# RMSNorm sums of squares: tiles added on GpSimd ahead of a single TensorE matmul

## The edit

The eight squares of norms A, B, F and R are added tile on tile before TensorE sees them. ScalarE writes the first square into the float32 tile that later holds the reciprocal root; GpSimd adds the other seven one after the other (steps `acA`, `acB`, `acF`, `acR`), the last add writing bf16; one matmul adds over the partitions. Norm C stays as it was. The times of many steps in `program_order` are set anew.

```diff
 # program_order
-        put(0.8 * k + 2.5, "ssA", 0, k)
+        if k:
+            put(0.8 * k + 1.2, "acA", 0, k)
...
                 if i >= 56:
-                    put(end + 0.05, "sqF", s, i - 56)
-                    put(end + 3.6, "ssF", s, i - 56)
+                    put(end + 0.55, "sqF", s, i - 56)
+                    if i > 56:
+                        put(end + 0.55, "acF", s, i - 56)
+                    if i == 63:
+                        put(end + 3.6 + 1.5, "ssF", s, 0)
...
-                put(u + 9.6, "hst", c, i)
+                put(u + 13.6, "hst", c, i)
                 put(u + 8.5, "y", c, i)
                 put(u + 10.3, "sqR", c, i)
-                put(u + 12.8, "ssR", c, i)
+                if i:
+                    put(u + 12.5, "acR", c, i)
                 if i == 7:
-                    put(u + 12.7, "rsR", c, 0)
+                    put(u + 12.7 + 1.5, "ssR", c, 0)
+                    put(u + 12.7 + 2.0, "rsR", c, 0)
                     for j in range(8):
                         put(u + 15.1 + 0.8 * j, "ysR", c, j)
                     if c + 1 < NC:
                         for k in range(8):
                             put(end + 9.3 + 1.7 * k, "sqA", c + 1, k)
-                            put(end + 11.5 + 1.7 * k, "ssA", c + 1, k)
-                        put(end + 26.0, "rsA", c + 1, 0)
+                            if k:
+                                put(end + 12.0 + 1.7 * k, "acA", c + 1, k)
+                        put(end + 26.0 + 1.5, "ssA", c + 1, 0)
+                        put(end + 26.0 + 2.0, "rsA", c + 1, 0)
...
                 put(end + 1.1, "sqB", c, i)
-                put(end + 2.6, "ssB", c, i)
+                if i:
+                    put(end + 0.6, "acB", c, i)
...
 # TensorE
-                def add_square(bank, kind, c, i):
-                    n = SQ_NO[kind, c, i]
-                    e.wait_ge(a_sq, n + 1)
-                    e.matmul(bank[:], lhsT=mean1024[:], rhs=sq[n % NSQ][:], start=(i == 0), stop=(i == 7)).then_inc(p_ss, 1)
+                def add_partitions(bank, kind, c):
+                    n = SQ_NO["ac" + kind[2:], c, 7]
+                    e.wait_ge(g_ac, n + 1)
+                    e.matmul(bank[:], lhsT=mean1024[:], rhs=sq[n % NSQ][:], start=True, stop=True).then_inc(p_ss, 1)
 # ScalarE: the first square goes to the tile of the root, the others to sq
+                        if i == 0:
+                            e.wait_ge(v_ysC, 4 * c + 4)
+                            act(rsB[:], X[c % 3][:, i, :], AF.Square).then_inc(a_sqB0, 1)
+                        else:
+                            square(kind, c, i, X[c % 3][:, i, :])
...
 # GpSimd
+                    elif kind in ("acA", "acB", "acF", "acR"):
+                        n = SQ_NO[kind, c, i]
+                        total = {"A": rsA, "B": rsB, "F": rsF, "R": rsR}[kind[2]]
+                        if i == 1:
+                            e.wait_ge({"A": a_sqA0, "B": a_sqB0, "F": a_sqF0, "R": a_sqR0}[kind[2]], c + 1)
+                        else:
+                            e.wait_ge(g_ac, SQ_NO[kind, c, i - 1] + 1)
+                        e.wait_ge(a_sq, n + 1)
+                        out = sq[n % NSQ] if i == 7 else total
+                        e.tensor_tensor(out=out[:], in0=total[:], in1=sq[n % NSQ][:], op=ALU.add).then_inc(g_ac, 1)
```

More of the change, by code:

```diff
@@ L103, in program_order @@
         put(0.8 * k, "sqA", 0, k)
-        put(0.8 * k + 2.5, "ssA", 0, k)
+        if k:
+            put(0.8 * k + 1.2, "acA", 0, k)
         put(9.5 + 0.8 * k, "hnA", 0, k)
         gelu_unit(18.0 + 1.8 * k, 0, k)
-    put(9.0, "rsA", 0, 0)
+    put(8.6, "ssA", 0, 0)
+    put(9.6, "rsA", 0, 0)
     for n in range(NMIX):
@@ L133, in program_order @@
                         if 2 <= pos // 4 <= NMLP:
-                            put(end + 12.3, "keepW", 0, pos // 4 - 1)
+                            put(end + 11.8, "keepW", 0, pos // 4 - 1)
             if kind == "W":
@@ L142, in program_order @@
                 if i >= 56:
-                    put(end + 0.05, "sqF", s, i - 56)
-                    put(end + 3.6, "ssF", s, i - 56)
+                    put(end + 0.55, "sqF", s, i - 56)
[3 more added lines that the diff above has]
+                        put(end + 3.6 + 1.5, "ssF", s, 0)
                 if i % 16 in MLP_NEXT:
-                    put(end + 0.1, "ldW", s, i)
+                    put(end + 5.05, "ldW", s, i)
                     for k in MLP_NEXT[i % 16]:
@@ L149, in program_order @@
                         if s == 0 and n < 16:
-                            put(end + 9.0, "keepW", 0, n)
+                            put(end + 9.2, "keepW", 0, n)
             elif kind == "gel":
@@ L153, in program_order @@
             elif kind == "xr":
-                put(end - 1.0, "pre", c, i)
-                put(end + 0.2, "xh", c, i)
+                put(end - 3.2, "pre", c, i)
+                put(end + 0.05, "xh", c, i)
                 put(end + 1.2, "his", c, i)
@@ L162, in program_order @@
                 put(u + 0.05, "ln1", c, i)
-                put(u + 1.8, "exp2", c, i)
-                put(u + 3.4, "ln2", c, i)
+                put(u + 2.3, "exp2", c, i)
+                put(u + 2.9, "ln2", c, i)
                 put(u + 4.1, "st1", c, i)
-                put(u + 5.6, "exp3", c, i)
+                put(u + 6.1, "exp3", c, i)
                 put(u + 5.4, "st2", c, i)
-                put(u + 9.6, "hst", c, i)
+                put(u + 13.6, "hst", c, i)
                 put(u + 8.5, "y", c, i)
                 put(u + 10.3, "sqR", c, i)
-                put(u + 12.8, "ssR", c, i)
+                if i:
+                    put(u + 12.5, "acR", c, i)
                 if i == 7:
-                    put(u + 12.7, "rsR", c, 0)
+                    put(u + 12.7 + 1.5, "ssR", c, 0)
+                    put(u + 12.7 + 2.0, "rsR", c, 0)
                     for j in range(8):
@@ L189, in program_order @@
                 put(end + 2.5, "cy", c, i)
-                put(end + 3.4, "csq", c, i)
+                put(end + 3.7, "csq", c, i)
                 if i == 3:
-                    put(end + 4.8, "ssC", c, 0)
+                    put(end + 5.1, "ssC", c, 0)
                     put(end + 5.8, "rsC", c, 0)
@@ L197, in program_order @@
                 put(end - COST["wo"], "wo", c, i)
-                put(end + 0.2, "woe", c, i)
+                put(end + 0.7, "woe", c, i)
                 put(end + 1.1, "sqB", c, i)
-                put(end + 2.6, "ssB", c, i)
+                if i:
+                    put(end + 0.6, "acB", c, i)
                 if c + 1 < NC:
@@ L204, in program_order @@
                     put(end + 0.1, "ldO", c, 0)
-                    put(end + 4.0, "rsB", c, 0)
+                    put(end + 4.0 + 1.5, "ssB", c, 0)
+                    put(end + 4.0 + 2.0, "rsB", c, 0)
                     for k in range(8):
@@ L209, in program_order @@
         if s >= 0:
-            put(base + 4.0, "rsF", s, 0)
+            put(base + 4.0 + 1.5, "rsF", s, 0)
             for k in range(8):
-                put(base + 5.6 + 0.9 * k, "fin", s, k)
+                put(base + 5.4 + 0.9 * k, "fin", s, k)
                 if k % 2:
-                    put(base + 6.6 + 0.9 * k, "store", s, k // 2)
+                    put(base + 6.4 + 0.9 * k, "store", s, k // 2)
         for m in range(4):
@@ L225 @@
 PLAN = program_order()
-SQUARES = {"sqA": "ssA", "sqB": "ssB", "sqF": "ssF", "sqR": "ssR"}
-SQ_NO = {(SQUARES[kind], c, i): n for n, (kind, c, i) in enumerate(p for p in PLAN if p[0] in SQUARES)}
-assert list(SQ_NO) == [p for p in PLAN if p[0] in SQUARES.values()]
+SQ_NO = {("ac" + kind[2:], c, i): n for n, (kind, c, i) in enumerate(p for p in PLAN if p[0] in ("sqA", "sqB", "sqF", "sqR") and p[2])}
+SQ_STEP = list(SQ_NO)
+assert SQ_STEP == [p for p in PLAN if p[0] in ("acA", "acB", "acF", "acR")]
+SS_NO = {p: n for n, p in enumerate(p for p in PLAN if p[0] in ("ssA", "ssB", "ssF", "ssR"))}
 def build():
@@ L303, in build @@
         a_sq, a_csq = sem("a_sq"), sem("a_csq")
+        a_sqA0, a_sqB0, a_sqF0, a_sqR0 = (sem(f"a_sq{n}0") for n in "ABFR")
         a_rsA, a_rsB, a_rsF, a_rsR, a_rsC = (sem("a_rs" + n) for n in "ABFRC")
@@ L312, in build @@
         g_pre, g_his, g_hst, g_y = sem("g_pre"), sem("g_his"), sem("g_hst"), sem("g_y")
-        g_prA, g_hsA, g_z = sem("g_prA"), sem("g_hsA"), sem("g_z")
+        g_prA, g_hsA, g_z, g_ac = sem("g_prA"), sem("g_hsA"), sem("g_z"), sem("g_ac")
         def mix_in(n):
@@ L421, in _ @@
                     if kind == "ssA":
-                        if i == 0 and c > 0:
+                        if c > 0:
                             e.wait_ge(a_lru, 9 * (8 * c - 1) + 2)
-                        add_square(banks[3], kind, c, i)
+                        add_partitions(banks[3], kind, c)
                     elif kind == "ssB":
-                        if i == 0:
-                            e.wait_ge(a_rsR, 2 * c + 1)
```

(59 more changed lines are left out.)

## The program it belongs to

```python
def rmsnorm(x, g):
    y = x * lax.rsqrt(jnp.mean(x * x, axis=-1, keepdims=True) + EPS)
    return y * g

h = rmsnorm(x, norm_mix_g)                                   # norm A
gate_b, gate_c, v, x_r, g = jnp.split(h @ w_in, split_pts, axis=-1)
y_conv = gate_b * causal_dwconv(gate_c * v, conv_w)
y_rnn = rg_lru(causal_dwconv(x_r, rnn_conv_w) + rnn_conv_b) * jax.nn.gelu(g)
y = jnp.concatenate([rmsnorm(y_conv, g_norm_conv),           # norm C, 512 channels
                     rmsnorm(y_rnn, g_norm_rnn)], axis=-1)   # norm R
x = x + y @ w_out
h = rmsnorm(x, norm_mlp_g)                                   # norm B
x = x + jnp.square(jax.nn.relu(h @ w_mlp_in)) @ w_mlp_out
out = rmsnorm(x, final_norm_g)                               # norm F
```

## The kernel as it stood

| what | before |
|---|---|
| median of 3 runs | 1755.12 us (1752.67 to 1909.48) |
| the profiled execution | 1769.8 us |
| its span in the trace, slowest core | 1768.3 us |
| TensorE busy | 1631.5 us, 92%, 6931 matmuls in the trace |
| VectorE busy | 904.6 us, 51% |
| ScalarE busy | 887.6 us, 50% |
| GpSimd busy | 460.7 us, 26%, 610 instructions |
| chain that ended last, by engine | PE 54%, ACT 11%, DMA 10%, issue 9%, DVE 9%, POOL 5% |

### One profiled run, no edit

The page is one execution under the profiler, slowest core; times in us unless marked ns, Lnnn a source line. Parts: engine busy times, 40 slices in busy tenths (PEclk is TensorE's granted clock), DMA queues, the critical chain, the costliest instruction groups (busy, mean ns, idle before and its releaser), DMA issues.

```text
span 1768.3 us, 24686 instructions; the slowest of 8 cores (1743.8 to 1768.3 us)
## 1 busy us (share of the span) xinstructions
PE 1631.5 (92%) x6931; PEld 710.6 (40%) x7072; DVE 904.6 (51%) x1158; ACT 887.6 (50%) x1509; POOL 460.7 (26%) x610
## 2 busy tenths in 40 slices
PE   5556799999999999999999999999999999999997
PEld 1122344444444444444444444444444444444443
DVE  1464255734565365644657345663656446573322
ACT  3673466435664366624665356633666246642212
POOL 0130133312332133311333123321333113331321
PEclk9887898899899999999999999999999999999998
DMA  8995479865532373324633365333743345341632
GB/s 196 210 215 167 166 167 225 219 201 175 193 133 97 142 238 143 143 96 170 225 130 128 134 183 198 120 110 129 238 143 143 112 166 178 117 143 48 214 120 95
DMA packets 43331, 281.63 MB, mean 159 GB/s; under 512 B 4928, under 2 KB 4928, under 8 KB 13120
## 3 DMA queue, kind: packets, MB, share of 16 engines
q1 hardware_dynamic: 39456, 252.78, 41.3%
q0 software_dynamic: 3744, 27.26, 9.7%
HBM read 263.25 MB, written 44.04 MB: 174 GB/s over the span
## 4 chain that ended last, share of the span: by engine, by line
PE 54%; ACT 11%; DMA 10%; issue 9%; DVE 9%; POOL 5%; ACTq 0%; DVEq 0%; POOLq 0%; SPq 0%; another core or an unknown queue 0%
PE bank L522 16%; PE bank L510 14%; PE bank L456 10%; PE bank L489 10%; ACT s_tr L528 5%; DMA ws<-s_mring 4%; DVE s_acc L708 3%; DVE s_acc L665 3%; DMA s_mring<-wf 3%; POOL s_gl L816 3%; DMA s_fring<-wf 3%; PE bank L417 2%; DVE s_ti L704 2%; POOL s_z L830 2%; ACT s_rt L528 2%
## 5 line engine op out<-in xcount | busy, mean ns | idle before, releaser
L510 PE MATMUL bank<-s_hTb,s_fring 128*128 128x512 bf16 x2005 | 501.3, 402 | 9.1 <-DVE s_x L759 5.0
L522 PE MATMUL bank<-s_z,s_fring 128*128 128x512 bf16 x1997 | 480.9, 386 | 20.3 <-POOL s_z L830 13.3
L456 PE MATMUL bank<-s_hTa,s_mring 128*128 128x512 bf16 x1764 | 452.2, 402 | 25.1 <-DMA s_mring<-wf 8.9
L830 POOL TENSOR_TENSOR s_z<-s_rt 128x512 bf16<-128x512 f32 x256 | 296.1, 1158 | 583.1 <-ACT s_rt L528 583.0
L510 PEld LDWEIGHTS bank<-s_hTb,s_fring 128*128 128x128 bf16 x2048 | 208.2, 102 | 275.2 <-issue 127.6
L522 PEld LDWEIGHTS bank<-s_z,s_fring 128*128 128x128 bf16 x2048 | 202.8, 99 | 277.1 <-issue 76.5
L759 DVE TENSOR_TENSOR s_x<-bank,s_x 128x512 f32<-128x512 f32 x256 | 172.3, 684 | 263.6 <-PE bank L522 256.8
L528 ACT ACTIVATE s_sq<-s_x 128x512 bf16<-128x512 f32 x192 | 119.4, 627 | 358.1 <-DVE s_x L748 221.5
L456 PEld LDWEIGHTS bank<-s_hTa,s_mring 128*128 128x128 bf16 x1792 | 183.0, 102 | 262.6 <-issue 116.0
L528 ACT ACTIVATE s_rt<-bank 128x512 f32<-128x512 f32 x256 | 151.0, 591 | 155.4 <-PE bank L510 144.5
L665 DVE SCALAR_TENSOR_TENSOR s_acc<-s_xh,s_pv,s_acc 128x512 f32<-128x512 f32 x192 | 160.9, 838 | 105.6 <-ACT s_acc L528 77.9
(11 more groups left out here) (55 smaller groups left out, 1048.5 us busy)
## 6 DMA issues: line engine op xcount, KB each, us to landing
s_fring<-ws SPq DMA_DIRECT2D x112, 1024.0 KB, 6.9
s_mring<-ws SPq DMA_DIRECT2D x70, 1024.0 KB, 7.2
s_x<-x SPq DMA_DIRECT2D x32, 512.0 KB, 11.6
s_fring<-wf POOLq DMA_DIRECT2D x16, 1024.0 KB, 15.5
ws<-s_fring SPq DMA_DIRECT2D x16, 1024.0 KB, 9.9
y<-s_x SPq DMA_DIRECT2D x32, 512.0 KB, 4.2
s_mring<-wf POOLq DMA_DIRECT2D x10, 1024.0 KB, 16.8
ws<-s_mring SPq DMA_DIRECT2D x10, 1024.0 KB, 18.0
```

Source lines behind the costliest of these rows:

```text
L456: mm = e.matmul(banks[pos % 2][:], lhsT=wv[:, k, k0:k0 + 128], rhs=hTa[:, k, :], start=(k == 0), stop=(k == 7))
L510: mm = e.matmul(bank[:], lhsT=wv[:, k, f0:f0 + 128], rhs=hTb[:, k, :], start=(k == 0), stop=(k == 7))
L522: mm = e.matmul(bank[:], lhsT=wv[:, f % 4, j * 128:(j + 1) * 128], rhs=zb[:, f, :], start=(f == 0), stop=(f == 7))
L830: e.tensor_tensor(out=zb[:, i % 8, :], in0=rt[n % NRT][:], in1=rt[n % NRT][:], op=ALU.mult).then_inc(g_z, 1)
```

## Measured

New time over old: 1.0081, so slower.

| what | before | after |
|---|---|---|
| median | 1755.19 us (5 runs) | 1770.49 us (5 runs) |
| ratio after / before | | 1.0081, 95% interval 1.0066 to 1.0096 |
| matmuls in the trace | 6931 | 6848 (all of them recorded) |
| TensorE busy | 1631.5 us on core 6, 1591.7 us on core 1 | 1535.1 us on core 1 |
| GpSimd busy | 460.7 us | 706.5 us |

The kernel became 0.8% slower, about 14 us. The profile before fell into an execution in which cores 4 to 7 had a lower clock, so cores 0 to 3 of it (1743.8 to 1749.5 us) stand for "before" from here on; the slowest core after took 1764.8 us.

The account below looks back on a forecast made before the run. The prediction took TensorE as the bound in the steady chunks, busy 194.89 of 200 us. Its terms, 45 - 13 - 8 - 6 + 5 = 23 us saved, gave 1732 us, range 1706 to 1757.

Parts of the forecast that it names:

- The chain: Between last recurrent tile and first output matmul: product, square, root, twelve scalings run beside TensorE; slack about a microsecond.
- its new cost: One GpSimd add now stands in this chain before the root, in part hidden: about 1 us x 8 = 8 us more.
- The worth of the matmuls taken out: In the steady chunks' TensorE stream: 196 matmuls x 0.23 us = 45 us saved if each shortens the stream.
- 13 us where the chain rules: Before the first output matmul, TensorE arriving earlier only waits: 7 x 8 x 0.23 = 13 us of the saving lost.
- waits that vanish: TensorE's waits for single squares go with the removed matmuls and give back 5 us.
- the later start, the z products and the tail: Adds ahead of the z products, the later start and the longer tail cost about 6 us.
- the way to slower: GpSimd's in-order queue delays z and sums; TensorE stands 2.5 us at 32 matmuls, 80 us, 1790 us; over 2% slower: 0.10.

## Looking back

### Why the prediction was wrong

It was forecast that the kernel would take 23 us less, 1732 us; it takes 14 us more (ratio 1.0081, 1.0066 to 1.0096). **The main cause is GpSimd's adds for the next chunk's norm A, in the stretch between the last recurrent tile and the first output matmul.** They delay norm R's sum: at its matmul TensorE stands 4.2 us in each of chunks 1 to 6 (mean of eight cores), and behind this wait its granted clock is 0.50 for 3.4 or 6.8 us, in 47 of 48 cases. With these adds cut to 8 of 512 columns in chunks 1 to 7, all places and waits kept, TensorE stands 1.0 us there, the clock does not fall behind it, and the ratio to the kernel before goes from 1.0081 to 0.9954, 22 us.

*The chain was named rightly and its new cost was sized too small.* The prediction said that a chain (product on GpSimd, square, root, twelve scalings on VectorE) sets the first output matmul there, and that one GpSimd add of about 1 us comes into it, 8 us in all. That step failed: the stretch between the last recurrent unit and the first output matmul grew by 5.3 us in each of six chunks (39.7 to 45.0 us), 32 us. TensorE's idle time in it rose by 5.1 us (2.6 to 7.7) and the lower clock costs 1.9 us, while the eight matmuls that are gone give back 1.7 us: 5.3 us. TensorE takes the delay at norm R's sum, in the middle of the chain, and not at its end: before and after it comes to the output matmuls without a wait for the scalings. The parts of the stretch along the chain, as means of chunks 1 to 6 in us (`xr` 7 is the last recurrent unit):

| kernel | `xr` 7 to product | product to root | root to last scaling's end |
|---|---|---|---|
| before | 25.5 | 4.7 | 11.3 |
| after | 26.2 | 8.2 | 12.4 |
| norm A behind norm R's root | 24.7 | 5.0 | 17.0 |
| the same, norm A's adds on 8 columns | 24.6 | 5.0 | 11.5 |
| places of the change, adds on 8 columns | 25.2 | 6.0 | 11.3 |
| norm A by eight matmuls | 25.3 | 6.1 | 11.3 |
| the kernel before with the new lags alone | 25.1 | 5.2 | 12.8 |

The prediction counted norm R's own add and passed over the adds of another norm that the new order puts before it. Three of them, 1.62, 1.36 and 1.15 us, stand in GpSimd's queue between the product and norm R's last add, and ScalarE, which shares two square buffers among all norms, waits for them with norm R's square behind it.

Chunk 1 is an exception. In chunks 2 to 6 the stretch grew from 39.6 to 44.8 us, and with the adds on 8 columns it is 40.0 us, so there nearly all of the growth is the adds' size. In chunk 1 it grew from 40.1 to 45.7 us and stays at 45.0 us with the short adds; the kernel before with only the new lags (times in the program order) of steps outside the sums takes 44.7 us there, and its first output matmul waits 3.39 us for the DMA of its weights on core 1. So in chunk 1 the adds alone do not hold the time; why those weights land later was not traced.

*Moving these adds out of the way doesn't help, because VectorE then pays.* With norm A's squares and adds behind norm R's root the root comes 3.2 us sooner after the product, but the scalings run beside the adds, six of the twelve at 1.64 us instead of 0.74 in the trace, and the kernel takes the same 1770.5 us. With the adds on 8 columns in that place it takes 1742.4 us. So neither of the two places tried in this stretch is free: ahead of the root the adds lengthen GpSimd's part of the chain, behind it VectorE's. The Trainium skill, page "SBUF — State Buffer", section "SBUF: two separate sides", says that VectorE with two SBUF inputs and GpSimd reading SBUF take turns on one pair of ports, held for a whole instruction. The trace agrees in that scaling and add go in step 1.57 us apart, while the VectorE add with one input in PSUM stays at 0.68 us. It does not show that the two exclude each other for their whole recorded length, since 1.57 us is less than the 1.89 us of one scaling and one add by themselves. The prediction had read 1.33 and 1.73 us for one GpSimd product and took from it only what GpSimd loses, not what VectorE loses.

*The worth of the matmuls taken out was overstated.* The sum had 45 us for 196 matmuls of 0.23 us, less 13 us where the chain rules, and 5 us for waits that vanish. The 0.23 us were read on core 6 at a granted clock of 0.96; at full clock the distance is 0.216 us. The waits for single squares did vanish (6.4 us in 450 to 1650 us), but all waits of TensorE together grew from 49.4 to 91.9 us there. Norms B and F gave 2.4 us a chunk for 14 matmuls (28.9 to 27.6 us and 36.3 to 35.2 us), near their 3.0 us. Norm R's six between the first and the last recurrent tile gave nothing that shows: the 98.3 us there are also met by the kernel before with the new lags alone (the new times of the other steps), all matmuls in place. What sets that stretch was not traced; TensorE's idle time in it grew from 5.9 to 8.6 us. The two sides of this one comparison also differ in clock: cores 0 to 3 before lost 3.4 us a chunk there to a lower granted clock (0.82 from 839 to 855 us on core 1), the cores after 0.1 us. With norm A put back to eight matmuls, 168 matmuls are out, 36 us by their distance of 0.216 us, and the kernel is 12 us faster than before, a third of it.

*The start was undersized.* About 6 us were put down for the later start, the z products and the tail together. The first unit starts 10.1 us later, since seven adds follow one another 1.35 us apart behind the DMA issues; 6.2 us of it are left when chunk 1 begins. The tail cost nothing on balance: from chunk 7 on the kernel takes 3.1 us less.

*What was named as the way to slower was the right place, at the wrong size.* It spoke of TensorE standing 2.5 us at each of 32 sums. It stands for GpSimd's last add six times in 1200 us, 21.9 us, one sum in each chunk, that of norm R. The three other sums of a chunk do not wait.

Not settled: how much of the 3.5 us between product and root is GpSimd's own time and how much ScalarE's wait for a buffer, since a larger ring of buffers was not tried; how much of the loss the lower clock would keep if the wait were shorter; and what the new lags do together with the adds. By themselves they gave 1.0021 (0.9999 to 1.0042), with the stretch before the output matmuls at 41.7 us instead of 39.7.

### What to carry to other kernels

Before work moves from a full engine to a half-idle one, look at the stretch in which a chain through that engine releases the full one: a share of 26% over the kernel says nothing of the few microseconds there. Count everything that the in-order queue will hold between the chain's steps, also work of another chunk, and price GpSimd's two-input adds on both engines, since here a VectorE scaling beside one took 1.64 us instead of 0.74. Look at TensorE's clock behind a wait as well as at the wait: here 4.2 us of waiting cost another 1.9 us. A matmul that is taken out is worth its distance in the stream only where nothing else sets the pace: here 168 of them, 36 us by that distance, gave 12 us.

### What was not expected of the hardware

Behind a wait of 3.2 to 4.6 us at norm R's sum TensorE's granted clock was 0.50 for 3.4 or 6.8 us in 47 of 48 cases, and 24 matmuls took 7.12 us; with the short adds, behind 1.08 us of waiting, 24 matmuls took 5.34 us.

A float32 add of 128 x 512 on GpSimd took 1.15 us alone and 1.35 to 1.62 us beside VectorE; a VectorE scaling of 0.74 us took 1.64 us beside it in the rows above, where both had all inputs in SBUF. The pair comes out every 1.57 us, less than the sum of the two alone, 1.15 + 0.74 = 1.89 us. Even adds of 8 columns reached 0.4 to 0.65 us beside such VectorE instructions and 0.20 us elsewhere. Dependent adds on GpSimd leave 0.20 us between one's end and the next's start, so a sum of eight tiles takes seven steps of 1.35 us, 9.5 us, while the same sum on TensorE follows the squares: at the start of the kernel before, the last square ended at 15.09 us and the last matmul at 15.82 us.
